# Moving stage transitions of a fused transformer kernel, tile by tile, into the neighbouring blocks

**Trace summary.** The page is one execution under the profiler, slowest core; times in us unless marked ns, Lnnn a source line. Parts: engine busy times, 40 slices in busy tenths (PEclk is TensorE's granted clock), DMA queues, the critical chain, the costliest instruction groups (busy, mean ns, idle before and its releaser), DMA issues. The chain is left out here.

```text
span 2658.2 us, 37952 instructions
## 1 busy us (share of the span) xinstructions
PE 2369.7 (89%) x14784; PEld 1855.9 (70%) x14784; DVE 1376.9 (52%) x2354; ACT 894.5 (34%) x1995; POOL 536.4 (20%) x392
## 2 busy tenths in 40 slices
PE   6999999999978998589999659999749999999889
PEld 3556565656655776478888558887539989999767
DVE  3555665565554244379992233433334555555554
ACT  3332333233321100133331124555115565555422
POOL 0433442344250000024440000000001101111123
PEclk8999999999989998899999869999879999999989
DMA  7110111011002222223332112220022212322112
GB/s 259 48 56 24 55 55 55 24 47 55 16 33 82 86 90 78 63 80 95 96 95 95 49 48 64 64 64 33 32 54 72 72 54 76 86 72 72 56 45 83
DMA packets 222166, 178.34 MB, mean 67 GB/s; under 512 B 11988, under 2 KB 197059, under 8 KB 218847
## 3 DMA queue, kind: packets, MB, share of 16 engines
q1 hardware_dynamic: 221536, 176.32, 22.1%
q10 hardware_dynamic: 511, 0.37, 0.0%
HBM read 174.57 MB, written 2.10 MB: 66 GB/s over the span
## 5 line engine op out<-in xcount | busy, mean ns | idle before, releaser
L244 PE MATMUL bank<-dsw_slabs_r,dsw_h_high_r 128*128 128x384 f32 x1536 | 401.7, 342 | 15.0 <-DVE dsw_slabs_r L2416 11.8
L786 PE MATMUL bank<-h_fm,slab_ring 128*128 128x512 f32 (+1 forms) x768 | 303.0, 526 | 9.0 <-DVE inverse_t L1278 6.5
L244 PEld LDWEIGHTS bank<-dsw_slabs_r,dsw_h_high_r 128*128 128x128 f32 x1536 | 272.5, 189 | 24.3 <-DVE dsw_slabs_r L2416 12.1
L244 PE MATMUL bank<-dsw_slabs_r,dsw_h_fm_r 128*128 128x384 f32 x768 | 258.3, 336 | 0.0
L786 PEld LDWEIGHTS bank<-h_fm,slab_ring 128*128 128x128 f32 x768 | 136.6, 193 | 102.4 <-issue 88.6
L1697 DVE SCALAR_TENSOR_TENSOR ffn_gated_fm<-ffn_grid,ffn_conv_columns,ffn_gated_fm 128x512 f32<-128x512 f32 x176 | 194.8, 1107 | 14.5 <-ACT ffn_gated_fm L1667 9.1
L244 PE MATMUL bank<-ffn_h_high_r,slab_ring_r 128*128 128x512 f32 x480 | 150.4, 392 | 8.6 <-PEq L536 8.6
L2416 DVE TENSOR_TENSOR dsw_slabs_r<-dsw_slabs,dsw_slabs_r 128x1536 fp32r<-128x1536 f32 x48 | 84.3, 1758 | 131.2 <-ACT dsw_slabs_r L2322 131.1
L244 PEld LDWEIGHTS bank<-dsw_slabs_r,dsw_h_fm_r 128*128 128x128 f32 x768 | 144.6, 188 | 0.0
L244 PE MATMUL bank<-fox_slabs_r,fox_h_high_r 128*128 128x384 f32 x512 | 134.5, 344 | 6.9 <-DVE fox_slabs_r L2001 6.9
L220 DVE CAST slab_ring_r<-slab_ring 128x2048 fp32r<-128x2048 f32 (+1 forms) x32 | 37.1, 1158 | 185.4 <-DMA slab_ring<-in_w_in 66.6
(11 more groups left out here) (463 smaller groups left out, 5180.3 us busy)
## 6 DMA issues: line engine op xcount, KB each, us to landing
dsw_slabs<-in_dsw_w_in SPq DMA_DIRECT2D x144, 256.0 KB, 4.5
slab_ring<-in_w_in SPq DMA_DIRECT2D x52, 512.0 KB, 3.9
slab_ring<-in_w_ada SPq DMA_DIRECT2D x16, 1024.0 KB, 4.9
fox_slabs<-in_fox_w_in SPq DMA_DIRECT2D x64, 256.0 KB, 4.8
slab_ring<-in_w_up SPq DMA_DIRECT2D x30, 512.0 KB, 4.6
ada_slabs<-in_w_ada SPq DMA_DIRECT2D x4, 2048.0 KB, 14.0
ffn_third_slab<-in_w_up SPq DMA_DIRECT2D x14, 512.0 KB, 5.1
slab_ring<-in_w_down SPq DMA_DIRECT2D x14, 512.0 KB, 4.3
```

The lines of the kernel that those rows point to most:

```text
L244: last = nc.tensor.matmul(o, w[i], a[j], start=start and n == 0, stop=stop and n == 2)
L786: last = nc.tensor.matmul(bank[bk][:, o:o + cols.stop - cols.start], w[:, j, k, :], hT[:, k, cols], start=(k == 0), stop=(k == KT - 1))
```

**Timings so far.**

| what | value |
|---|---|
| median of 3 runs | 2659.87 us (2658.23 to 2660.36) |
| profiled execution: its own time, its span | 2660.03 us, 2658.2 us |
| PE busy | 2369.7 us (89%) |
| DVE, ACT, POOL busy | 1376.9, 894.5, 536.4 us |
| one scaling of 128x512 and one addition of 128x512 on DVE | 0.74 and 0.69 us |
| one sum of squares of 128x1024 on ACT | 1.04 us |
| one power of -1/2 on POOL | 1.01 us |
| two matmuls of 128x128 by 128x512, at granted clock 1.00 | 0.62 us, one issued every 0.23 us |

**Reference program.**

```python
def ffn_sublayer(stream, shift, scale, gate, g_pre, g_post, w_up, conv_w, w_down, rows, cols):
    h = modulate(rms_norm(stream, g_pre), shift, scale)
    a, u = jnp.split(h @ w_up, 2, axis=-1)
    a = dwconv2d(a, conv_w, rows, cols)
    y = (jax.nn.silu(a) * u) @ w_down
    return stream + gate * rms_norm(y, g_post)
...
def fox_mixer(h, w_in, b_f, q_g, k_g):
    proj = h @ w_in
    q = rms_norm_2(proj[..., :INNER] ..., q_g)
    ...
    f_logit = proj[..., 4 * INNER:] + b_f
    c = jnp.cumsum(jax.nn.log_sigmoid(f_logit), axis=1)
    o = fox_attention(q, k, v, c)
...
# the whole: x is 512 tokens by 1024
yx = merge_branches(fx, ox, zx, gtx, dn_norm, w_fourier, w_dn, w_out)   # end of the first mixer
x = x + gt1 * rms_norm(yx, norm_post_mix)
x = ffn_sublayer(x, sh2, sc2, gt2, ...)
cos, sin = rotary_tables(positions)
for i in range(2):                                   # fox, then dsw
    h = rms_norm_2(x, norm_g[i])
    o, gate = fox_mixer(h, ...) if i == 0 else dsw_mixer(h, cos, sin, ...)
    x = x + (o * jax.nn.silu(gate)) @ w_out
```

**Change tried.** The norm stages and the post-norm are replaced by a class `Tail`. Its steps for the sums, the scaling and the additions go token tile by token tile at the end of the block that makes the products; the rows are turned there too. The feature-major stores (high part by ACT, low part by DVE, in the ffn partly by POOL) stand at the beginning of the next stage's block, where the first product waits slice by slice. The weights of the first head pair are loaded and split in the block ahead of the head pipelines. The forget gate's products, transposes and sums stand between the chunks of the first fox period, as `product3` of the rounded operands; the angles and sines of the rotary tables stand in the first dsw period. The front stage clears its semaphores and waits for all engines at its end; the fox stage as a whole no longer does. The slabs that follow the head pipelines are loaded when all pairs have been projected, where they were loaded one pair earlier; in dsw their splits move one period later.

```diff
         xt = sb(es, "x_tm", [P, TX, DM])
         ring = Ring(sb(es, "slab_ring", [P, 2, 4096]))
...
                 ct = sb(ph, "ctx_tm", [P, TC, DM])
...
+                        act.wait_ge(self.sq, b - 1)
+                    nc.scalar.activation(self.junk[:, b % 2], bank[b][:], ACT.Square, accum_out=ts[:, 0, b:b + 1]).then_inc(self.sq, 1)
...
+            def x_squares(self, act, t, s, n):
+                act.wait_ge(s, n)
+                if t:
+                    act.wait_ge(self.xsq, t)
+                nc.scalar.activation(self.junk[:, 2:4].rearrange("p a n -> p (a n)"), xt[:, t, :], ACT.Square, accum_out=ts[:, 3, t:t + 1]).then_inc(self.xsq, 1)
+            def rows_act(self, act, t):
+                act.wait_ge(self.rstd, 2 * t + 2)
+                nc.scalar.activation(self.tmp[:, t, :], xt[:, t, :], ACT.Identity, scale=ts[:, 5, t:t + 1]).then_inc(self.row_act, 1)
...
+            def post_rstd(self, pool, t):
+                pool.wait_ge(self.sq, 2 * t + 2)
...
+                nc.gpsimd.tensor_tensor(ts[:, 2, t:t + 1], ts[:, 1, t:t + 1], half[:, 0:1], ALU.pow).then_inc(self.post, 1)
...
+            def x_rstd(self, pool, t):
+                pool.wait_ge(self.xsq, t + 1)
+                nc.gpsimd.tensor_scalar(ts[:, 4, t:t + 1], ts[:, 3, t:t + 1], 1.0 / DM, EPS, ALU.mult, ALU.add).then_inc(self.rstd, 1)
+                pool.wait_ge(self.rstd, 2 * t + 1)
+                nc.gpsimd.tensor_tensor(ts[:, 5, t:t + 1], ts[:, 4, t:t + 1], half[:, 0:1], ALU.pow).then_inc(self.rstd, 1)
+            def scale(self, dve, t):
+                dve.wait_ge(self.post, 3 * t + 3)
+                for a in range(2):
+                    c = slice(512 * a, 512 * a + 512)
+                    nc.vector.scalar_tensor_tensor(self.tmp[:, t, c], bank[2 * t + a][:], ts[:, 2, t:t + 1], gtrow[:, self.part, c], ALU.mult, ALU.mult).then_inc(self.scaled, 1)
+            def residual(self, dve, t):
+                for a in range(2):
+                    c = slice(512 * a, 512 * a + 512)
+                    dve.wait_ge(self.scaled, 2 * t + a + 1)
+                    nc.vector.tensor_tensor(xt[:, t, c], (xt if self.xin is None else self.xin)[:, t, c], self.tmp[:, t, c], ALU.add).then_inc(self.x, 1)
+            def turn(self, pe, free, n):
+                pe.wait_ge(free, n)
+                for t in range(TX):
+                    pe.wait_ge((self.row_dve, self.row_act)[t % 2], t // 2 + 1)
+                    for k in range(KT):
+                        last = nc.tensor.transpose(bank[k][:, t * P:(t + 1) * P], self.tmp[:, t, k * P:(k + 1) * P], ident)
+                        if t == TX - 1:
+                            last.then_inc(self.turned, 1)
...
+            def store_high(self, act, hi, sc, sh, at=0):
+                for k in range(KT):
+                    act.wait_ge(self.turned, k + 1)
+                    nc.scalar.activation(hi[:, at + k, :], bank[k][:], ACT.Identity, scale=sc[:, k:k + 1],
+                                         bias=sh[:, k:k + 1] if sh is not None else 0.0).then_inc(self.high, 1)
+            def store_low(self, dve, hi, lo, sc, at=0):
+                for k in range(KT):
+                    dve.wait_ge(self.high, k + 1)
+                    nc.vector.scalar_tensor_tensor(lo[:, at + k, :], bank[k][:], sc[:, k:k + 1], hi[:, at + k, :].bitcast(F32), ALU.mult, ALU.subtract).then_inc(self.low, 1)
...
+            def store_shifted(self, dve, h, hi, lo, sc, sh):
...
+                    nc.vector.tensor_scalar(h[:, k, :], bank[k][:], sc[:, k:k + 1], sh[:, k:k + 1], ALU.mult, ALU.add).then_inc(self.plain, 1)
+                    if k % 2 == 0:
+                        dve.wait_ge(self.plain, k + 1)
+                        nc.vector.tensor_tensor(lo[:, k, :], h[:, k, :], hi[:, k, :].bitcast(F32), ALU.subtract).then_inc(self.low, 1)
...
+            def low_odd_k(self, pool, h, hi, lo):
...
+                    nc.gpsimd.tensor_tensor(lo[:, k, :], h[:, k, :], hi[:, k, :].bitcast(F32), ALU.subtract).then_inc(self.low_odd, 1)
...
                     "mix_loads fourier_products fourier_stored mix_products gates_ready fourier_gated delta_gated merged mix_out").split())
-                post_act, post_pool, post_dve = post_norm(0, ph, "mix", xin=x0)
+                tail = Tail("mix", ga[:].rearrange("p a m n -> p (a m n)").rearrange("p (t n) -> p t n", t=TX), fo, part=0, xin=x0)
...
+                        tail.turn(pe, tail.scaled, 8)
...
-                        post_act(act, lambda e, b: e.wait_ge(m_w, 8 if b % 2 else b // 2 + 1))
+                        for t in range(TX):
+                            tail.squares(act, t, lambda e, b: e.wait_ge(m_w, 4 * (b % 2) + b // 2 + 1))
+                        for t in range(TX):
+                            tail.x_squares(act, t, tail.x, 2 * t + 2)
+                            if t >= 2:
+                                tail.rows_act(act, 2 * t - 3)
...
-                        post_pool(pool)
+                        for t in range(TX):
+                            tail.post_rstd(pool, t)
+                        for t in range(TX):
+                            tail.x_rstd(pool, t)
...
-                        post_dve(dve)
-                        ring.split(dve, 23)
+                        for t in range(TX - 1):
+                            tail.scale(dve, t)
+                        dve.wait_ge(m_w, 8)
+                        tail.residual(dve, 0)
+                        tail.scale(dve, TX - 1)
+                        for t in range(1, TX):
+                            tail.residual(dve, t)
+                        for t in (0, 2):
+                            tail.rows_dve(dve, t)
...
+        def fox_high(act, n, half):
...
+        def ffn(before):
...
-                norm_stage("ffn", [(xt, 0, wsc[:, 2, :], shf[:, 2, :])], h2, hi=h2h)
...
+                            for i, g in enumerate(("fox_q_norm_2", "fox_k_norm_2")):
...
+                                if f == 0:
+                                    pe.wait_ge((before.low, before.low_odd)[k % 2], k // 2 + 1)
...
+                        tail.turn(pe, tail.scaled, 8)
...
+                        before.low_odd_k(pool, h2, rounded(h2h), rounded(h2))
...
+                        before.store_high(act, rounded(h2h), wsc[:, 2, :], shf[:, 2, :])
...
+                        for half_ in range(2):
+                            fox_high(act, 0, half_)
+                        done = lambda e, b: e.wait_ge(w_o, b + 1)
+                        for t in range(TX - 1):
+                            tail.squares(act, t, done)
+                        tail.x_squares(act, 0, tail.x, 2)
+                        tail.squares(act, TX - 1, done)
+                        tail.x_squares(act, 1, tail.x, 4)
+                        tail.rows_act(act, 1)
+                        for t in range(2, TX):
+                            tail.x_squares(act, t, tail.x, 2 * t + 2)
+                        tail.rows_act(act, 3)
...
+                        before.store_shifted(dve, h2, rounded(h2h), rounded(h2), wsc[:, 2, :], shf[:, 2, :])
                         nc.vector.memset(pad[:], 0.0).then_inc(f_z, 1)
+                        ring.split(dve, 1)
...
-                        post_dve(dve)
+                        for half_ in range(2):
+                            fox_low(dve, 0, half_)
+                        for t in range(TX):
+                            tail.scale(dve, t)
+                            tail.residual(dve, t)
+                        for t in (0, 2):
+                            tail.rows_dve(dve, t)
...
+        def fox_out(oT_, hi, h, hh):
+            o_p, o_a = sem("fox_wo_products"), sem("fox_residual_added")
+            tail = Tail("fox", h[:].rearrange("p k n -> p (k n)").rearrange("p (t n) -> p t n", t=TX), hh)
...
+                    dsw_load_half(sp, 0, 1)
+                    sp.wait_ge(*ring.uses(2))
+                    dsw_load_half(sp, 0, 0)
...
+                    tail.turn(pe, o_a, 8)
...
+                    dsw_high(act, 0, 1)
+                    tail.x_squares(act, 0, o_a, 5)
+                    dsw_high(act, 0, 0)
+                    for t in (1, 2):
+                        tail.x_squares(act, t, o_a, 5 + t)
+                    tail.rows_act(act, 1)
+                    tail.x_squares(act, 3, o_a, 8)
+                    tail.rows_act(act, 3)
...
+                    for t in (0, 2):
+                        tail.rows_dve(dve, t)
...
+                        fox_load_pair(sp, 1)
...
-                        sp.wait_ge(f_p, NC * (N - 1))
+                            fox_load_pair(sp, n)
+                        sp.wait_ge(f_p, NC * N)
...
+                                if c == 0:
+                                    pe.wait_ge(before_.low, k + 1)
...
+                        def forget_logits():
+                            pe.wait_ge(g_w, 2)
+                            for k in range(KT):
```

(183 more changed lines are left out.)

261 lines of the change are left out of this document (105 added, 156 removed).

**Outcome.** Change in run time: -3.7%.

The changed kernel took 2562.11 us (median of 4 runs, 2556.26 to 2562.95), the kernel before 2660.11 us beside it. The ratio is 0.9628, 95% interval 0.9612 to 0.9645: 98 us less, against a forecast of 2562.

What follows compares the result with a forecast made beforehand. PE bounds the kernel at 89% busy, but a serial chain over DVE, ACT and POOL bounds the three pauses; gains of 25, 47 and 30, together 102 us, less 4 us, give 2562 us, range 2543 to 2584.

Steps and rivals of the forecast that it cites:

- Pauses of 16, 12 and 7 us left: After mixer, ffn and fox: only the last tile's work follows the last product, leaving 16, about 12 and 7 us.
- The slow feed of the first ffn product costs 2 us: Start of ffn: the first eight slices come at DVE's pace, about 1.2 us each with its extra pass, costing 2 us.
- Fox's first period costs 12 us (feed 4, forget gate 8): Fox start: slices at DVE's pace, 0.8 us each, cost 4 us; forget gate's 24 matmuls, transposes and sums 8 us.
- nothing for the clock: Shorter pauses may leave PE at the half clock for less time; no gain was counted for it.
- Feed and rotary tables cost 6 us in the last attention stage (dsw): Dsw start: slices at DVE's pace cost 3 us; the rotary chain waiting for small loads behind the weights some 3 us.
- Barrier and later slabs cost 4 us: Extra barrier after the front, and later slabs and splits at the end of dsw: 4 us against the gains.
- Slower only if every one of 32 head pairs lost more than 3 us: Head pipelines: inserted waits or reordered slab slots stall every pair, eating 98 us: about 2672 us; chance of slower 0.02.

**Why the prediction was right.**

**The main cause.** PE had no product in three pauses, after the mixer, after the feed-forward stage (ffn) and after the forget-gate attention (fox): 42.8, 70.9 and 42.9 us, in which a chain over DVE, ACT, POOL and weight loads ran while PE had little or nothing to do. The change cut them to 19.0, 13.1 and 7.3 us. That is 117.1 us less of pauses in a span that became 103.7 us shorter; 14.7 us came back in the stages. Each part was undone alone. Waiting for all four token tiles at every step costs 35 us again (pauses of 29.1, 27.6 and 16.2 us). Issuing the first weights in a block of their own, with their split behind it, costs 30 us. Letting the first product wait for all eight slices of its input costs 14 us. Running the forget gate's steps in a row costs 3 us, which is within the noise of its time (its trace shows 5.8 us in the fox stage). With all four undone in one kernel the time is 0.9942 of the kernel before, and its pauses are 86.0 us longer than the changed kernel's, where the single edits add up to 84.8. So in the pauses no part hides another, and the gain is, all but about 15 us, the sum of these four things taken out of one serial chain.

**What the clock had to do with it.** One could say that PE gained by spending less time at 1.2 GHz, since its mean granted clock rose from 0.952 to 0.971. But a faster clock shortens the time in which PE is busy, and that fell by only 9.2 us of the 103.7, the dropped work of the old forget gate included. The clock went with the pauses: with all four parts undone it was 0.952 again. Its rise is a side effect.

Term by term, the forecast against the traces:

- *Pauses of 16, 12 and 7 us left.* Measured 19.0, 13.1 and 7.3. After the mixer I was 3 us short. The trace has two causes: the step ahead of POOL's root of tile 0 was held for 3.7 us, and ACT, waiting for the next root to write the rows of tile 1, squared the last tile of x 3.1 us late. With ACT squaring first, the pause measured 17.0 us.
- *The slow feed of the first ffn product costs 2 us.* The forecast was too small by a factor of three, the worst-sized term: the ffn took 5.9 us more, all of it in this product, which took 13.3 us instead of 7.4. DVE and POOL deliver two slices in 2.62 us, 1.31 a slice, and POOL's last slice took 3.5 us instead of 1.3, with PE idle for 3.18 us. The forecast had nearly the pace (1.2 us) but made only 2 us of it: eight slices at 1.3 us last 10.5 us, where 24 matmuls at 0.23 us take 5.5. With the last slice no longer held the product took 11.0 us, so the pace makes about 3.6 us and the held slice 2.3. PE was also at a granted clock of 0.50 for its first 6.3 us, against 3.1 before, and while it was, its own pace was a slice in 1.28 us, so that there the two cannot be told apart. PE is busy to the end of the ffn, so nothing of this is won back.
- *Fox's first period costs 12 us (feed 4, forget gate 8).* Measured 7.9. The forget gate's PE work was there: 5.5 us of logits, 0.4 of transposes, a wait of 1.1 and 2.4 of sums, 9.4 together. The feed cost nothing and 1.3 us came back: PE came out of the short pause at a granted clock of 1.00 and made the first 24 matmuls in 5.4 us, at DVE's pace of 0.67 us a slice; before, at 0.50 for the first 5 us, they took 6.7. The forecast had counted nothing for the clock.
- *Feed and rotary tables cost 6 us in the last attention stage (dsw).* Measured 0.8. The table rows are stored by 1893.9 us, while PE works through the chunks of the first pair without a wait.
- *Barrier and later slabs cost 4 us.* Not seen: the mixer ended 1.3 us earlier, inside the 3 us by which that mark moved from kernel to kernel, and the stretch behind the dsw heads was 0.3 us longer.
- *Slower only if every one of 32 head pairs lost more than 3 us.* To reach the 2672 us named for this case it would take 3.4 us a pair. The heads of both stages together took 8.6 us more, 0.3 a pair.

So the mechanism was as forecast, but its sizes were not: +3 and +1 us in the first two pauses and +4 in the ffn stand against -4, -5 and -5 in the last three terms. They leave the profiled execution 6 us under the forecast. That the median was met within a us is luck on two counts: the errors cancel in part, and the other executions took 5 to 7 us more than the profiled one, of which no term spoke.

**What stays open.** Against the kernel before, the version with all four parts undone is still about 15 us faster. Its trace, whose span is 9.3 us shorter, puts 4.4 us in the pause after the ffn together with the fox heads (50.3+335.2 against 70.9+319.1) and 9.0 in the pause after fox (33.9 against 42.9), and takes some back elsewhere. Candidates are the forget gate's own block with 64 matmuls of 10.4 us in full precision, the ten small loads that held the dsw block, and splits of the stored input in two passes instead of one. None of these was undone alone, so which of them it is remains open.

**What to carry to other kernels.**

Read a stage transition as PE's pause from the last product to the next first one, and write down each step behind the last product: only the last tile's steps need to stand there, its transposes included. Issue loads in a neighbouring block: a block that only issues 16 of them stopped every engine for 11 to 12 us. Check the queues around the last tile for steps that wait for an earlier one's result; there about 2 us were still lost in the pause after the mixer, and about 2 at the start of the ffn.

**What the runs showed of the hardware.**

**POOL is held by DVE's additions.** The timeline of the changed kernel after the mixer, DVE, ACT and POOL:

```profile
1104.93 3.69 DVE L582 TENSOR_TENSOR x_tm<-fourier_channels,gates 128x512 f32<-128x512 f32 x6
1104.96 3.71 POOL L568 TENSOR_SCALAR tail_sums<-tail_sums 128x1 f32<-128x1 f32 x1 [2.40 <-ACT fourier_out_fm L548]
...
1110.80 1.15 ACT L552 ACTIVATE gates<-x_tm,tail_sums 128x1024 f32<-128x1024 f32 x1 [2.16 <-POOL tail_sums L570]
...
1111.85 1.04 ACT L548 ACTIVATE fourier_out_fm<-x_tm 128x1024 f32<-128x1024 f32 x1
...
1128.24 3.50 POOL L618 TENSOR_TENSOR ffn_h_fm_r<-ffn_h_fm,ffn_h_high_r 128x512 fp32r<-128x512 f32 x1 [1.35 <-DVE ffn_h_fm L610]
1128.38 1.16 DVE L1754 MEMSET ffn_grid<- 128x1320 f32 x1 [0.22 <-issue]
1129.46 1.16 DVE L220 CAST slab_ring_r<-slab_ring 128x2048 fp32r<-128x2048 f32 x1
1130.66 3.23 DVE L223 TENSOR_TENSOR slab_ring_r<-slab_ring,slab_ring_r 128x2048 fp32r<-128x2048 f32 x1
```

A POOL instruction on 128x1 elements, elsewhere 0.19 us, lasted 3.71 us. It began 0.03 us behind the first of six DVE additions with both inputs in SBUF and ended 0.05 us behind the last. POOL's slice of 1.28 us took 3.50, and DVE's subtraction beside it 3.23 where it took 2.29 once DVE had been made to wait for the slice; the slice then took 1.26 us. The Trainium skill, "SBUF — State Buffer", section "Who interferes with whom", says that a DVE instruction with two SBUF inputs contends with a GpSimd instruction that reads SBUF, and that the order of issue decides which one is blocked. The rows agree that the two contend. They differ in that POOL stayed held over a run of six DVE instructions and not over one, and in that the slice was held although by the profile it began 0.14 us ahead of DVE.

**The same code drains fast or slowly.** After the last projection of fox, PE works mostly in short bursts. Two stretches of 8 us of this drain, first in the changed kernel, then in the one that waits for all four tiles at each step (busy us of PE, PEld, DVE, ACT, POOL, then granted clock, DMA share and GB/s; PEld is PE's loading of weights):

```profile
1784.50:1792.50 8.00, 6.61 (x36) 3.51 (x33) 4.68 (x15) 4.79 (x13) 1.87 (x1) 0.79 0.01 2
1792.50:1800.50 8.00, 5.48 (x56) 4.30 (x56) 0.29 (x1) 2.34 (x4) 0.00 (x0) 1.00 0.00 0
```

```profile
1813.00:1821.00 8.00, 8.00 (x30) 4.11 (x29) 3.61 (x10) 3.76 (x11) 1.53 (x1) 0.50 0.01 2
1821.00:1829.00 8.00, 5.69 (x33) 4.56 (x33) 1.05 (x3) 2.69 (x6) 0.00 (x0) 0.50 0.00 0
```

The edit does not touch this part, yet in the second the granted clock was 0.50 (1.2 GHz) in both stretches, and the drain took 46.0 us instead of 40.1. Of the eight traces, five have 40 to 41 us and three 45 to 46. What makes an execution go one way or the other was not tested. The difference is as large as the 5 to 7 us between the profiled execution of the changed kernel and its other three. Those were not traced, so it is only a guess that they lost it here.
